# The narrow gate columns' weights of a hybrid mLSTM/GLA decoder block: fetched and split at another place

**Profiler page.** How to read it: one execution, slowest core, us unless ns; L and a number is a source line. 1 busy time by engine, 2 the same in 40 slices (tenths; PEclk the granted TensorE clock), 3 DMA queues, 4 the chain that set the end, 5 groups by cost and what they waited for, 6 DMA issues and landing times.

```text
span 724.5 us, 12203 instructions; the slowest of 8 cores (721.4 to 724.5 us)
## 1 busy us (share of the span) xinstructions
PE 708.3 (98%) x4790; PEld 643.5 (89%) x4790; DVE 548.0 (76%) x917; ACT 436.0 (60%) x825; POOL 148.8 (21%) x206
## 2 busy tenths in 40 slices
PE   6999999999999999999999999999999999999996
PEld 6997989898989998988978988998889999889984
DVE  2887998989898988984578886767676756666554
ACT  4778764656565565374654865757557755665542
POOL 8205333242425235604600010100000000000000
PEclk9999999999999999999999999999999999999999
DMA  8801225231512105453333356464454766666641
GB/s 202 160 11 57 54 68 51 65 54 60 60 59 60 60 1 177 125 165 117 130 104 117 118 154 208 152 211 133 142 175 135 232 192 187 193 188 175 203 143 58
DMA packets 47929, 89.77 MB, mean 124 GB/s; under 512 B 3392, under 2 KB 10736, under 8 KB 47744
## 3 DMA queue, kind: packets, MB, share of 16 engines
q1 hardware_dynamic: 46896, 87.21, 42.5%
q0 software_dynamic: 832, 1.78, 0.9%
q10 hardware_dynamic: 144, 0.00, 0.0%
HBM read 87.93 MB, written 1.05 MB: 123 GB/s over the span
## 4 chain that ended last, share of the span: by engine, by line
PE 82%; DVE 12%; ACT 2%; DMA 2%; POOL 1%; issue 1%; SPq 0%; DVEq 0%
PE pair L1808 25%; PE pair L1810 25%; PE pair L1809 25%; DVE kc L1284 3%; DVE w_lo L1480 2%; DMA raw<-in_w_in 2%; DVE px L1323 2%; PE pair L2082 1%; DVE qc L1284 1%; PE pair L2175 1%; POOL xt_lo L549 1%; PE pair L1960 1%; PE pair L2097 1%; DVE decay L1310 1%; PE pair L1817 0%
## 5 line engine op out<-in xcount | busy, mean ns | idle before, releaser
L1480 DVE SCALAR_TENSOR_TENSOR w_lo<-raw,gains,w_hi 128x512 fp32r<-128x512 f32 x176 | 130.6, 777 | 42.8 <-ACT w_hi L672 42.4
L672 ACT ACTIVATE w_hi<-raw,gains 128x512 fp32r<-128x512 f32 x176 | 120.9, 718 | 60.7 <-PE pair L1810 60.7
L1808 PE MATMUL pair<-xt_hi,w_hi 128*128 128x256 f32 (+1 forms) x384 | 108.1, 281 | 0.1
L1809 PE MATMUL pair<-xt_lo,w_hi 128*128 128x256 f32 (+1 forms) x384 | 107.7, 280 | 0.0
L1810 PE MATMUL pair<-xt_hi,w_lo 128*128 128x256 f32 (+1 forms) x384 | 107.6, 280 | 0.0
L1478 DVE TENSOR_TENSOR w_lo<-raw,w_hi 128x512 fp32r<-128x512 f32 x80 | 55.0, 692 | 48.7 <-ACT w_hi L672 48.7
L672 ACT ACTIVATE w_hi<-raw 128x512 fp32r<-128x512 f32 x80 | 50.3, 631 | 54.9 <-PE pair L1810 54.9
L1808 PE MATMUL pair<-xt_hi,wk_hi 128*128 128x260 f32 x256 | 74.5, 291 | 3.6 <-DVE wk_lo L1196 3.0
L1808 PEld LDWEIGHTS pair<-xt_hi,w_hi 128*128 128x128 f32 x384 | 72.4, 188 | 0.7 <-issue 0.2
L1809 PE MATMUL pair<-xt_lo,wk_hi 128*128 128x260 f32 x256 | 72.9, 285 | 0.0
L1810 PE MATMUL pair<-xt_hi,wk_lo 128*128 128x260 f32 x256 | 72.7, 284 | 0.0
(11 more groups left out here) (370 smaller groups left out, 1850.6 us busy)
## 6 DMA issues: line engine op xcount, KB each, us to landing
raw<-in_w SPq DMA_DIRECT2D x64, 512.0 KB, 4.8
raw<-in_w_in SPq DMA_DIRECT2D x27, 512.0 KB, 4.7
raw<-in_xt SPq DMA_DIRECT2D x24, 260.0 KB, 6.2
xr<-in_xrows SPq DMA_DIRECT2D x4, 1024.0 KB, 4.9
raw<-in_wk_x SPq DMA_DIRECT2D x8, 512.0 KB, 4.9
raw<-in_w_out SPq DMA_DIRECT2D x8, 512.0 KB, 5.1
raw<-in_wq_x SPq DMA_DIRECT2D x8, 512.0 KB, 3.8
raw<-in_wv_x SPq DMA_DIRECT2D x8, 512.0 KB, 4.8
```

What stands on the lines that cost most here:

```text
L672: return nc.scalar.activation(to, src, func, **kw)
L1480: ins = stt(out=w_lo[:, n % RING, :], in0=src, scalar=gains[:, gain, kt:kt + 1], in1=hi, op0=ALU.mult, op1=ALU.subtract)
L1808: mm(dst, left_hi, right_hi, start=start, stop=False, skip_group_check=True)
L1809: mm(dst, left_hi, right_lo, start=False, stop=False, skip_group_check=True)
```

**Old kernel.**

- time, median of 3 runs (lowest to highest): 725.83 us (725.24 to 726.35)
- profiled execution: its own time: 726.26 us
- its span (first to last instruction, slowest core): 724.5 us
- spans of the eight cores: 721.4 to 724.5 us
- granted TensorE clock of the cores: 0.995 to 0.999
- PE busy: 708.3 us, 98%
- DVE, ACT, POOL busy: 76%, 60%, 21%
- chain that ended last, by engine: PE 82%, DVE 12%, ACT 2%, DMA 2%, POOL 1%, issue 1%

**Computes.**

```python
h = rmsnorm(x, mix_norm_g)
u = h @ w_in                                   # (2048, 1024) @ (1024, 3608)
# 512 512 512 512 4 4 256 256 512 512 16 columns wide
mq, mk, mv, mo, mi, mf, gq, gk, gv, gr, ga = jnp.split(u, IN_SPLIT_IDX, axis=-1)
qk = silu(causal_conv(concat([mq, mk]), conv_w, conv_b))
log_i = mi + mlstm_i_b                         # 4 columns
log_f = log_sigmoid(mf + mlstm_f_b)            # 4 columns
log_a = log_sigmoid(ga @ gla_wa2 + gla_ba) / 16.0   # 16 columns, then 16 -> 256
h_m = mlstm_chunkwise(mq, mk, mv, log_i, log_f)
h_g = gla_chunkwise(gq, gk, gv, log_a)
x = x + concat([head_rmsnorm(h_m) * sigmoid(mo), head_rmsnorm(h_g) * silu(gr)]) @ w_out
# then memory cross-attention, a squared-ReLU MLP, and a final RMSNorm
```

**Patch.** The gate columns' weights come in two transfers in place of three (the eight mLSTM columns are neighbours in `w_in`), into a compact tile of 24 columns, and GpSimd issues them when the second pair of key weights has landed, behind the small constants and not ahead of them. They are scaled in the middle of the GLA keys' low parts and split straight into the tails of `wgk_hi` and `wgk_lo`; TensorE waits for the low part (`gate_w_lo`). The layout `wg`, which only group 7 reads, is made by eight copies on GpSimd during group 2.

```diff
-        wg_raw = sb("wg_raw", [P, KT, G_PART], F32, in_px)
+        gates_raw = sb("gates_raw", [P, KT, N_GATES], F32, in_px)
...
@@ gpsimd
-            link(nc.gpsimd.memset(wg_raw[:], 0.0))
             nc.gpsimd.memset(wg[:].bitcast(F32), 0.0).then_inc(wg_clear, 1)
...
-            for to, col, n in ((R_I, C_MI, HEADS), (R_F, C_MF, HEADS), (R_A, C_GA, RANK)):
-                pool.dma_start(wg_raw[:, :, to:to + n], A["w_in"][:, col:col + n].rearrange("(k p) n -> p k n", p=P))\
-                    .then_inc(wg_in, 16)
...
             for dst, src in small:
                 pool.dma_start(dst, src).then_inc(const_in, 16)
+            raw_loaded(pool, 1)
+            for to, col, n in ((0, C_MI, 2 * HEADS), (2 * HEADS, C_GA, RANK)):
+                pool.dma_start(gates_raw[:, :, to:to + n], A["w_in"][:, col:col + n].rearrange("(k p) n -> p k n", p=P))\
+                    .then_inc(wg_in, 16)
...
-            pool.wait_ge(gate_w_lo, 1)
-            for side, first in ((wgk_hi, 0), (wgk_lo, G_PART)):
-                for to, src, n in ((0, R_I, HEADS), (HEADS, R_F, HEADS), (2 * HEADS, R_A, RANK)):
-                    ins = nc.gpsimd.tensor_copy(side[:, :, GKA + to:GKA + to + n],
-                                                wg[:, :, first + src:first + src + n].bitcast(F32))
-            ins.then_inc(gates_beside, 1)
+            def own_gate_weights():
+                pool.wait_ge(gate_w_lo, 1)
+                pool.wait_ge(wg_clear, 1)
+                inputs, forgets, rank = (GKA, HEADS), (GKA + HEADS, HEADS), (GKA + 2 * HEADS, RANK)
+                for side, to, (src, n) in ((wgk_hi, R_I, inputs), (wgk_hi, R_F, forgets), (wgk_hi, R_A, rank),
+                                           (wgk_hi, R_A2, rank), (wgk_lo, G_PART + R_I, inputs),
+                                           (wgk_lo, G_PART + R_F, forgets), (wgk_lo, G_PART + R_A, rank),
+                                           (wgk_hi, G_PART + R_A2, rank)):
+                    ins = nc.gpsimd.tensor_copy(wg[:, :, to:to + n], side[:, :, src:src + n].bitcast(F32))
+                ins.then_inc(own_gates, 1)
...
+                if g == 2:
+                    own_gate_weights()
@@ scalar
-                if k == 3:
-                    act.wait_ge(gate_w, 1)
-                    act.wait_ge(wg_clear, 1)
-                    run(wg[:, :, 0:R_A2], wg_raw[:, :, 0:R_A2], ACT.Copy).then_inc(gate_w_hi, 1)
-                    again = wg[:].rearrange("p k (b n) -> p k b n", b=2)[:, :, :, R_A2:R_A2 + RANK]
-                    run(again, over(wg_raw[:, :, R_A:R_A + RANK].unsqueeze(2), [P, KT, 2, RANK]), ACT.Copy).then_inc(gate_w_hi, 1)
...
                 run(wgk_hi[:, kt, 0:GKA], wgk_raw[:, kt, :], ACT.Copy, scale=gains[:, N_MIX, kt:kt + 1]).then_inc(pre_hi, 1)
+            act.wait_ge(gate_w, 1)
+            run(wgk_hi[:, :, GKA:], gates_raw[:], ACT.Copy).then_inc(gate_w_hi, 1)
             act.wait_ge(wa_in, 16 * (G_ROWS // G_BLOCK))
@@ vector
-                    dve.wait_ge(wg_in, 16 * 3)
-                    tt(wg_raw[:], wg_raw[:], over(gains[:, N_MIX, :].unsqueeze(2), [P, KT, G_PART]), ALU.mult)\
-                        .then_inc(gate_w, 1)
...
-            dve.wait_ge(gate_w_hi, 1)
-            tt(wg[:, :, G_PART:G_PART + R_A2], wg_raw[:, :, 0:R_A2], wg[:, :, 0:R_A2].bitcast(F32), ALU.subtract)\
-                .then_inc(gate_w_lo, 1)
...
-            low_gla_weights(range(KT))
+            low_gla_weights(range(KT // 2))
+            dve.wait_ge(wg_in, 16 * 2)
+            tt(gates_raw[:], gates_raw[:], over(gains[:, N_MIX, :].unsqueeze(2), [P, KT, N_GATES]), ALU.mult)\
+                .then_inc(gate_w, 1)
+            low_gla_weights(range(KT // 2, KT))
+            dve.wait_ge(gate_w_hi, 1)
+            tt(wgk_lo[:, :, GKA:], gates_raw[:], wgk_hi[:, :, GKA:].bitcast(F32), ALU.subtract).then_inc(gate_w_lo, 1)
@@ tensor
-            pe.wait_ge(gates_beside, 1)
+            pe.wait_ge(gate_w_lo, 1)
             keys_and_gates_product(0)
...
-            pe.wait_ge(gate_w_hi, 2)
+            pe.wait_ge(own_gates, 1)
             gate_product(g)
```

More of the change, by code:

```diff
@@ L345, in program @@
         keys_added = sem("keys_added")
-        halo_ready, gates_beside, gt_lo_ready = sem("halo_ready"), sem("gates_beside"), sem("gt_lo_ready")
+        halo_ready, own_gates, gt_lo_ready = sem("halo_ready"), sem("own_gates"), sem("gt_lo_ready")
         block = ctx.enter_context(nc.Block())
```

**Effect.** The kernel needs nearly the same time, 0.34% more.

The change made the kernel slower: 729.69 us in the median of 14 runs (727.28 to 731.46), where the kernel before took 726.83 in the runs beside it. The ratio is 1.0034, interval 1.0022 to 1.0046, about 2.5 us. The profiled execution took 730.12 us and its longest core span is 728.4.

The account below looks back on a forecast made before the run. The prediction took TensorE to bound the kernel, waiting in the opening for the second pair of key weights. It took 1.1 us for that pair's sooner landing off 725.8 us, giving 724.7 us, range 722.9 to 726.9.

Parts of the forecast that it names:

- the gain of the opening: Opening, before the GLA keys' product: moving the gate transfers behind the second key-weight pair gains between 0 and 1.4 us.
- The narrow gate transfers hold the second weight pair back: Opening, 10 to 13 us: full DMA engines move 184 GB/s against 294; moving these transfers lands the pair about 1.1 us sooner.
- The next product can't begin before some 25.7 us, and began near 27.1: End of the opening: the product waits for the gates' low part behind every GLA low part, limiting the gain to 1.4 us.
- the sum: Whole kernel: 725.8 us less the 1.1 us gained at the second weight pair gives 724.7 us.
- The gate transfers land only at 26 us and hold VectorE up: Opening: gate transfers issued into full queues stall the splits; product at 28.4 us, 1.3 us late, total 727.1 us.
- The shorter idle time may spare some of the slow clock: Opening, behind TensorE's wait ending at 16.29 us: less idle time may save some of the slow clock's 1.6 us.
- Nearly everything behind the opening is TensorE's chain, so the shift should reach the end: From the opening to the kernel's end: the 1.1 us shift carries through, giving 724.7 us.

**Why the prediction was wrong.**

The main cause: the changed kernel is 2.5 us slower because more of its cores lose TensorE's full clock behind two short pauses, one near 23 us and one near 320 us, and the slowest core sets the time. The prediction let the gain of the opening pass to the end unchanged and priced no loss of clock behind the pauses that remain; that step failed. Behind the pause near 320 us the granted clock lay at 0.83 in the mean of 20 us on four of eight cores of the profiled execution (3.4 us each), and on none before. Core spans of 725 us and more rose from 8% to 38% of all cores, while the median core span rose only from 723.0 to 723.5. Against the kernel before, the changed kernel stood at a ratio of 1.0034; with the pause near 320 filled with six useless matmuls it took 727.45 us, ratio 1.0012, and with the one at 23 us filled too 725.72 us, ratio 0.9983. The kernel before was filled as well: 726.26 us, ratio 0.9994, with the late filling, and 725.29 us, ratio 0.9982, with both its pauses filled. With the clock held, the two are level to within 0.5 us.

The traces leave no room for added work or waiting behind the opening. From the start of the GLA keys' product (the first one behind the opening) to the end of the wait near 320 us, cores whose clock held took 294.4 to 294.7 us in both kernels, and from there to their end 403.2 to 403.9 us; only cores with a fall took longer, 296.0 and 296.3 us in the first stretch and 406.4 to 406.6 in the second.

Point by point:

- The narrow gate transfers hold the second weight pair back: right, and larger than forecast. On the slowest cores ScalarE took the pair up at 12.14 us and no longer at 14.73, 2.6 us sooner, and in the mean of the eight cores 1.5 us sooner (12.2 against 13.7), where 1.1 was forecast. From 10 to 13 us the full DMA engines moved 271 GB/s against 184 on the slowest cores. Not all of it is the later issue that the prediction named: two transfers in the old place, where there had been three, already brought 0.6 of the 1.5 us. The Trainium skill, in "DMA: Bandwidth & Descriptors", section Specifications, says that pieces under 512 bytes miss the full rate; a piece of a gate transfer is 16 to 64 bytes (4 to 16 columns of 4 bytes), and the two rates agree with it.
- The next product can't begin before some 25.7 us, and began near 27.1: right for the new start, 25.85 on the slowest core; the old one was 26.84 and not 27.1, so the gain between the slowest cores was 1.0 us. The second half of the GLA weights landed where it had before (ScalarE at 23.30 against 23.16), though its transfers were issued 2.9 us sooner (11.85 against 14.72); the narrow ones ran beside them now, and the token rows queued behind them were issued sooner too; which of these held them is open. Over the eight cores the product's mean start went from 25.5 to 25.1 us, a gain of 0.4 where the sum took 1.1.
- The gate transfers land only at 26 us and hold VectorE up, named as the strongest way to a slower kernel: this didn't happen. VectorE scaled the gates at 21.42 us without waiting for them.
- The shorter idle time may spare some of the slow clock: this looked at the old pause alone. The old fall, 1.7 us by its rows (0.77 from 14 to 18 and 0.81 from 18 to 22 us on core 3), went on all six cores that had it. But TensorE resumed 2.6 us sooner (13.68 us against 16.29) and at full clock, while the next product could not begin before 25.85: a new pause, 2.8 us long on core 2. The clock fell behind it on cores 2 and 3; on core 2 that cost 4 x 0.04 + 4 x 0.38 = 1.7 us. The prediction's own terms allow such a pause of up to 1.3 us (1.1 from the pair and 1.6 from the clock, of which its bound of 25.7 us keeps 1.4), and it gave that no price in clock, without a reason. These two cores began their product sooner than the slowest core of before and ended it later: ScalarE had the second gate columns at 33.78 and 33.56 us against 33.30.
- Nearly everything behind the opening is TensorE's chain, so the shift should reach the end: this is the step that failed. The chain carries a shift only where the clock holds. The mean gain of 0.4 us was gone by 320 us (the eight cores end their wait there at 320.1 us in the mean, in both kernels), eaten by the fall on cores 2 and 3. Behind that wait, of about 1.79 us in both kernels, four cores lost another 3.4 us each, and none did before. Core 2 passed it 0.55 us behind the slowest core of before and ended 3.9 us behind it. Such falls need nothing of the change: with only its pause at 14 us filled, the kernel before lost its falls in the opening, and yet one of its eight traced cores fell near 320 us and its core spans of 725 us and more rose from 8% to 18%; it took 727.22 us, ratio 1.0009 (0.9998 to 1.0020), although its median core was 0.4 us shorter.

The Trainium skill, in "TensorE: Matmul & The Clock Gate", Part 1, says that the clock is gated between half and full rate by how busy TensorE has been of late. The stretches agree: 0.50 in one that lies wholly in a fall (324 to 328 us on core 2), 1.00 away from the falls, and values between where a stretch holds both.

What stays open: why one core falls behind the 1.79 us and its neighbour does not, and so why the change made these falls more frequent. Their waits are equal, and the time of arrival alone doesn't sort them: in the changed kernel the cores that ended the wait at 319.79, 319.84 and (two) 321.84 us fell, those at 318.72, 319.28, 319.61 and 319.94 did not, nor did those of the kernel before, at 318.11 to 321.29. The changed kernel with its transfers issued early took 728.30 us, ratio 1.0026 (1.0016 to 1.0036), and still had falls near 320 on three cores, so undoing the move of the transfers alone doesn't undo the loss. How much of the rest is the compact split was not tried by itself. GpSimd's eight copies cost nothing that shows: they lie in the stretch that took 294.4 to 294.7 us in both kernels. With both pauses filled the changed kernel's median core is 0.75 us behind that of the kernel before, with a mean start of the product of 25.2 us against 24.4: it waits for the gates' low part behind all the others (the product began 0.06 us after it on cores 0, 2 and 4), where the kernel before began 0.6 to 1.4 us ahead of its last low part; on four others the filling itself added 0.2 to 0.6 us.

**What to carry to other kernels.**

Where TensorE is busy nearly all the time, a pause has two prices, its length and the clock behind it, and the second can be the larger: a wait of 1.79 us cost up to 3.4 us more. When a change moves a pause, price the clock at the new place, and list every other pause behind it: here core spans with a fall's length grew more frequent in two kernels in which the wait near 320 us was as long as before. With eight cores read the spans of all of them: a median core 0.5 us longer and a slowest core 2.5 us longer point to rare events on single cores, and a few useless matmuls in the pause tell whether it is the clock.

**What the runs showed of the hardware.**

- A pause of about 1.79 us in otherwise unbroken matmuls was followed by a fall of the granted clock from 1.00 to 0.50 on four of eight cores of the changed kernel, and by none on the other four or on the eight of the kernel before.
- The falls had two sizes in these rows: 1.7 us lost behind the pauses of the opening, 3.4 us behind the shorter one near 320 us (one core of the kernel with its transfers issued early lost about 1.7 us there).
- Six 128x512 matmuls in that pause left 0.4 us of waiting, and no fall was seen behind it on the 32 traced cores of the four kernels that had them.
- With three transfers of 16 to 64 byte pieces in flight the full DMA engines moved 175 GB/s from 10 to 13 us in the mean of eight cores, with two transfers of 32 and 64 byte pieces 231, and with none issued before 12 us 264 (the small constants, too, were issued 3 us sooner then).
